# Two-layer encoder: an other order for small ScalarE and VectorE operations in the first common round and in the last light steps

**Trace summary.** One profiled execution on the slowest core, in us unless ns is written; L12 is line 12 of the kernel. 1 busy time (PEld: TensorE's weight loads), 2 busy tenths in 40 slices (PEclk: granted clock), 3 DMA queues, 4 the chain that ended last, 5 costly groups with the idle time before them and its releaser, 6 DMA issues.

```text
span 1421.4 us, 15846 instructions
## 1 busy us (share of the span) xinstructions
PE 1364.3 (96%) x6116; PEld 1086.9 (76%) x6116; DVE 1123.2 (79%) x868; ACT 932.0 (66%) x775; POOL 55.6 (4%) x42
## 2 busy tenths in 40 slices
PE   8999988999999889999999999999999999999986
PEld 6888866888876778777777777777777777777764
DVE  5444566555457777999999999999899999899976
ACT  5444453444335456887787888787787887878773
POOL 0000001000000000010010010010010001000000
PEclk9999999999999979999999999999999999999999
DMA  9655405555545458999999999999999999999991
GB/s 370 267 180 179 175 30 188 207 181 190 175 164 203 178 220 311 405 407 418 397 399 421 394 407 414 408 401 410 396 406 419 409 395 409 407 403 413 412 377 77
DMA packets 65086, 448.58 MB, mean 316 GB/s; under 512 B 7585, under 2 KB 7729, under 8 KB 12656
## 3 DMA queue, kind: packets, MB, share of 16 engines
q1 hardware_dynamic: 60912, 434.20, 77.4%
q0 software_dynamic: 4096, 13.33, 3.1%
HBM read 441.74 MB, written 6.55 MB: 315 GB/s over the span
## 4 chain that ended last, share of the span: by engine, by line
PE 77%; DVE 18%; ACT 3%; issue 1%; DMA 1%; SPq 0%; ACTq 0%; DVEq 0%
PE PS L1579 19%; PE PS L1581 18%; PE PS L1580 18%; DVE LOE L1405 6%; PE PS L1999 5%; DVE LOD L1405 5%; PE PS L2000 5%; PE PS L2018 2%; PE PS L2019 2%; PE PS L2031 2%; PE PS L2035 1%; PE PS L1587 1%; PE PS L1908 1%; ACT HI L820 1%; DVE LOD L1049 1%
## 5 line engine op out<-in xcount | busy, mean ns | idle before, releaser
L820 ACT ACTIVATE HI<-RAW 128x2048 fp32r<-128x2048 f32 x248 | 462.6, 1917 | 6.2 <-PE PS L1581 6.2
L1405 DVE TENSOR_TENSOR LOD<-RAW,HI 128x2048 fp32r<-128x2048 f32 x124 | 280.4, 2287 | 18.4 <-ACT HI L820 18.3
L1049 DVE TENSOR_TENSOR LOD<-RAW,HI 128x2048 fp32r<-128x2048 f32 x71 | 162.6, 2291 | 159.5 <-ACT HI L622 159.4
L1405 DVE TENSOR_TENSOR LOE<-RAW,HI 128x2048 fp32r<-128x2048 f32 x124 | 279.0, 2285 | 7.2 <-ACT HI L820 7.2
L622 ACT ACTIVATE HI<-RAW 128x2048 fp32r<-128x2048 f32 x71 | 135.9, 1914 | 193.1 <-PE PS L1581 187.9
L1999 PE MATMUL PS<-HI,XES 128*128 128x512 f32 x448 | 184.0, 411 | 12.5 <-DVE LOE L1405 7.9
L1579 PE MATMUL PS<-HI,XEH 128*128 128x512 f32 x448 | 187.5, 418 | 0.0
L1581 PE MATMUL PS<-HI,XEL 128*128 128x512 f32 x448 | 175.2, 391 | 0.0
L820 ACT ACTIVATE HI<-EXTRA 128x2048 fp32r<-128x2048 f32 x82 | 157.3, 1918 | 0.0
L1579 PE MATMUL PS<-HI,XTH 128*128 128x512 f32 (+1 forms) x384 | 147.9, 385 | 3.9 <-DVE XTL L1060 3.9
L1581 PE MATMUL PS<-HI,XTL 128*128 128x512 f32 (+1 forms) x384 | 146.2, 381 | 0.0
(11 more groups left out here) (249 smaller groups left out, 2196.5 us busy)
## 6 DMA issues: line engine op xcount, KB each, us to landing
RAW<-in_we SPq DMA_DIRECT2D x254, 1024.0 KB, 7.8
EXTRA<-in_we SPq DMA_DIRECT2D x82, 1024.0 KB, 7.9
RAW<-in_w SPq DMA_DIRECT2D x71, 1024.0 KB, 4.9
RAW<-in_w SPq DMA_DIRECT2D x3, 512.0 KB, 8.4
acc_rows<-X POOLq DMA_DIRECT2D x3, 512.0 KB, 4.5
MTF<-in_memt SPq DMA_DIRECT2D x4, 256.0 KB, 6.9
XTF<-in_xt SPq DMA_DIRECT2D x1, 1024.0 KB, 14.1
X<-in_x SPq DMA_DIRECT2D x1, 1024.0 KB, 19.8
```

Of the source, the lines that this page charges most:

```text
L820: nc.scalar.activation(HI[:, split_slot(o)], raw_buf(n), ACT.Copy).then_inc(hi_done, 1)
L1049: nc.vector.tensor_tensor(LOD[:, u % RD], RAW[:, u % R], HI[:, u % RD].bitcast(f32), ALU.subtract).then_inc(lo_done, 1)
L1405: nc.vector.tensor_tensor(lo_slot(split_slot(o)), raw_buf(n), HI[:, split_slot(o)].bitcast(f32), ALU.subtract).then_inc(lo_done, 1)
```

**Old kernel.**

| what | value |
|---|---|
| median of 3 runs | 1422.54 us (1422.36 to 1423.28) |
| the profiled execution's own time | 1423.24 us |
| its span in the profile | 1421.4 us |
| PE busy | 1364.3 us (96%) |
| DVE busy | 1123.2 us (79%) |
| ACT busy | 932.0 us (66%) |
| DMA, mean | 316 GB/s over the span |
| one HI unit on ACT (line 820) | 1917 ns mean |
| one remainder unit on DVE (line 1405) | 2285 to 2287 ns mean |

**Task.**

```python
def _swiglu(h, w_gate, w_up, w_down):
    return (jax.nn.silu(h @ w_gate) * (h @ w_up)) @ w_down

y = jnp.zeros_like(t)                       # t: 256 tokens x 1024, float32
for e in range(N_EXPERTS):                  # 8 experts, hidden width 3584, two per token
    y = y + combine[:, e:e + 1] * _swiglu(t, w_gate[e], w_up[e], w_down[e])
```

**Patch.** In the first common round (r == LAG) ACT does the HI units b+5 and b+6 ahead of `heavy_hidden_hi(1)`, and `gathered_hi_small(1, 1)` directly behind the silu; DVE does the remainder of b+5 ahead of `heavy_hidden_lo(1)`. In the last light steps ACT does HI units END+2 and END+3 ahead of `light_hidden_hi(ls - 1)`; DVE does the last multiplication (`light_mult(ls + 1)`) ahead of the remainder of END+12, and the last `light_hidden_lo` ahead of the remainder of END+13.

```diff
                 if r == LAG:
+                    hi_units(b + 5, 2)
                     heavy_hidden_hi(1)
                     gathered_hi_small(1, 0)
+                    heavy_silu(r, b + 2)
+                    gathered_hi_small(1, 1)
                 else:
                     light_hidden_hi(ls - 1)
-                heavy_silu(r, b + 2)
-                hi_units(b + 5, 1)
-                if light_gather(r) is not None:
-                    gathered_hi_small(light_gather(r), 1)
-                hi_units(b + 6, 1)
+                    heavy_silu(r, b + 2)
+                    hi_units(b + 5, 1)
+                    if light_gather(r) is not None:
+                        gathered_hi_small(light_gather(r), 1)
+                    hi_units(b + 6, 1)
...
             y_out(NE - 2, 2)
+            hi_units(END + 2, 2)
             light_hidden_hi(ls - 1)
-            hi_units(END + 2, 2)
             light_gate(ls, END + 2)
...
                 if r == LAG:
+                    lo_units(b + 5, 1)
                     heavy_hidden_lo(1)
                     gathered_lo_small(1, 0)
                 else:
                     light_hidden_lo(ls - 1)
-                lo_units(b + 5, 1)
+                    lo_units(b + 5, 1)
...
-            lo_units(END + 10, 3)
+            lo_units(END + 10, 2)
             light_mult(ls + 1)
+            lo_units(END + 12, 1)
+            light_hidden_lo(ls + 1)
             lo_units(END + 13, 1)
-            light_hidden_lo(ls + 1)
```

**Outcome.** The edit hardly moved the run time (-0.29%).

| | before | changed |
|---|---|---|
| median of 13 runs each | 1424.12 us (1422.36 to 1427.59) | 1420.11 us (1418.19 to 1422.60) |
| ratio, 95% interval | | 0.9971 (0.9962 to 0.9981) |
| profiled execution, own time | 1423.24 us | 1421.9 us |
| its span | 1421.4 us | 1420.1 us |

The account below looks back on a forecast made before the run. The prediction took PE's waits for operands in the tail as the bound. Savings of about 4.0, up to 2.2 and 1.5 us summed to about 7.7 us; it expected 1415.0 us, between 1411.5 and 1418.5 us.

Parts of the forecast that it names:

- the stretch behind PE's last expert matmul keeps its length: End of the kernel, after the last expert matmul: its duration was taken as unchanged, so earlier gains would carry through fully.
- The first wait: Last light steps: PE's 4.6 us wait for END+2's remainder shrinks, as HI starts at 1363.94 us; about 4.0 us saved.
- The low clock behind that wait: Some eleven light matmul steps after the wait took 0.43 instead of 0.23 us; if idling caused it, up to 2.2 us saved.
- DVE's swap at the very end: Multiplication no longer queues behind END+12's remainder, taking most of PE's 1.9 us wait for the last hidden tile; say 1.5 us.
- The first common round: Two HI units fit ACT's 6.62 us idle time, but PE runs without a wait there; only slack, 0 to 0.5 us.
- The way to a slower time: Last twelve units: brief PE waits slow 96 or so matmuls, costing about 17 us, time near 1434 us; slower chance 0.02.

**Why the forecast of 1415 us missed.**

The forecast was a gain of 7.5 us on the 1422.54 us known of the kernel before, so 1415.0 us, with a range of 1411.5 to 1418.5 us. The changed kernel took 1420.11 us, 5.1 us more. Of these, 1.6 us lie in the kernel before, whose median of 13 runs is 1424.12 us, and 3.5 us in the change, which gained 4.0 us. The direction was right, the size was about half of what was forecast.

Both profiled executions are counted here from one event just ahead of the last light steps, ACT's copy to Y (1362.67 us before, 1363.46 us after). "PE's last release" is the moment at which DVE's last operand arrives and the last group of expert matmuls can start.

- **The step that failed: "the stretch behind PE's last expert matmul keeps its length."** It went from 15.4 us (1405.97 to the end of the span at 1421.4 us) to 20.7 us (1399.40 to 1420.1 us) in the profiled executions. Two things did it. PE's program has a register load and a taken branch there, over a second expert pass that these inputs do not need, and its next matmul comes 4.4 to 5.0 us behind PE's last release, whether 8 or 16 matmuls are left to run; before, those matmuls covered all but 0.50 us of it, after, they leave 2.76 us of idle time. And in that idle time the granted clock fell to 0.50, so the eight layer norm matmuls on the chain took 6.69 us instead of 3.70 us.
- **The main cause of the outcome is this load and branch.** With them in PE's program the change gains 4.0 us. With them taken out of both kernels it gains 9.0 us: 1423.88 us without the change (ratio to the kernel before 0.9991, 0.9982 to 1.0001), 1414.93 us with it (0.9940, 0.9923 to 0.9956). In the profiled executions 7.4 us were won up to the end of the last expert matmul; the idle time at the branch took back 2.3 us of it and the clock 3.0 us. That the clock has this share rests on traces: with 12 matmuls without use put ahead of the branch the granted clock stayed at 1.00 and the stretch from the copy to Y to the end fell from 56.6 to 53.7 us, but the timed ratio, 0.9963 (0.9950 to 0.9975), is not clearly another than the changed kernel's 0.9971. What the load and the branch cost each was not separated.
- The Trainium skill, "Runtime: NRT & Kernel Launch", section "Instruction fetch mechanics", says that a taken branch whose target is not among the instructions held forces a DMA fetch before the engine goes on. The trace agrees: a 16 KB transfer on an instruction queue near 1399.2 us, and PE's next matmul at 1402.16 us; without the load and the branch there is no such transfer and no gap. By its share of the stretch (3.0% of 16 engines over 3 us) the transfer took about 1.4 us, an estimate; what fills the rest of the 4.87 us is not shown.
- **The first wait, forecast to shrink by 4.0 us: right.** PE waited 4.6 us for the remainder of the third unit of the last light steps (END+2), because ACT began that unit's rounded copy (HI) only behind the small copy of the hidden tile. With HI first, PE's first matmul of that unit comes 5.44 us behind the copy to Y instead of 9.53 us, so 4.1 us.
- **The low clock behind that wait, forecast at up to 2.2 us: right, with 1.7 us measured.** The granted clock from 1369.5 to 1376.5 us went from 0.53 to 1.00; by the first matmul of the seventh unit (END+6) the gain was 5.8 us instead of 4.1 us. The low stretch stands at this place in the traces of all three kernels with the 4.6 us wait and in none of the five without it.
- **DVE's swap at the very end, 1.5 us: right for the last expert matmul, wrong for the time.** The swap puts the last multiplication and the last hidden remainder each ahead of one more weight remainder. It brought the end of that matmul 1.87 us forward (1401.27 us with the old order put back, 1399.40 us with the swap), but PE's last release stayed (1397.31 and 1397.29 us), and so did the layer norm's start (1402.14 and 1402.16 us). The swap took cover away from the branch: on the kernel before, alone, it measured 1.0001 (0.9991 to 1.0011), with 2.72 us of idle time in its trace. In the changed kernel putting the old order back measured 0.9965 (0.9950 to 0.9979), not told apart from 0.9971.
- **The first common round, 0 to 0.5 us: nothing against it, not tried alone.** The changed kernel's profiled execution ran 0.96 us behind the other as it came into this round (an HI unit on ACT at 542.69 against 541.73 us) and 0.73 us behind one round later (604.43 against 603.70 us), so 0.2 us. PE's waits in the round were 0.3 us before and 0.2 us after. That lag is older than the change's first place.
- **The way to a slower time** that was named (PE waits often and briefly, and the low clock spreads over the whole of the last units) did not come: the granted clock was 1.00 from 1360 to 1401 us. The clock did fall, but at the branch, in a place the forecast had taken for fixed.

Why the timed runs show 4 us and the two traces 1.3 us: 1.55 us of the 2.7 us between them are a low-clock stretch from 240.8 to 244.2 us that only the changed kernel's profiled execution has (0.50 against 1.00). The rest fits the clock at the branch: the 13 executions of the changed kernel have mean granted clocks from 0.989 to 0.992, those at 0.992 have spans of 1416.4 to 1416.7 us and those at 0.989 of 1420.1 and 1420.7 us, and the profiled one is of the latter. That the low clock at the branch comes in some executions and not in others would also explain why the 12 matmuls gained less in the timed runs than in the trace; which executions had it there was not seen, and stays open.

**What to carry to other kernels.**

Before a gain is summed up to the last matmul, look at what the engine does between it and the next work: a register load and a taken branch need a few microseconds (4.4 to 5.0 us behind the last release here), and are free only while the engine has that much released work queued. What then counts is when the last release comes, not when the last matmul ends: DVE's swap ended it 1.87 us sooner in the changed kernel's trace and left the last release where it was, and alone on the kernel before it gained nothing (1.0001). Putting the branch where the queue is full may be worth a try; no run here did that. An idle gap on TensorE is priced with the clock behind it: in the profiled execution 2.76 us of gap cost 3.0 us more.

**What the runs showed of the hardware.**

- The time from PE's last release to its first matmul behind the register load and the branch was 4.44 us (kernel before, 16 matmuls left), 4.87 us (changed kernel, 8 left), 4.83 us (changed kernel with DVE's old order, 16 left), 4.82 us (kernel before with DVE's new order, 8 left) and 4.96 us (changed kernel with 12 matmuls without use behind the 8 left). In the last one the array itself was busy until 0.09 us before; in the others the time hardly depends on its work.
- Twelve further matmuls of 128x512 ahead of the branch, 2.73 us of array time, moved the layer norm's start by 0.09 us at most (4.96 against 4.87 us).
- The low clock did not come at every wait. It came at the 4.6 us wait in all three traces that have it, and at the branch in both traces with an idle gap of over 2.7 us there (2.76 and 2.72 us), but in neither of the two with gaps of 0.50 and 0.87 us. Two short waits close together, of 0.8 and 1.9 us, left it at 1.00 in the kernel before, with and without the branch, and in the changed kernel with DVE's old order; in that last kernel without the branch it fell behind them (0.57 from 1398 to 1402 us). The Trainium skill, "TensorE: Matmul & The Clock Gate", section "What's actually happening", says that the clock is set by how busy PE has been recently and has the two levels 1.2 and 2.4 GHz. The trace agrees on the levels: the granted clocks are 0.50 and 1.00, and the matmul steps 0.43 and 0.23 us.
